# A four-layer encoder step on eight cores: who writes the state rows, how many tiles end a block, and which PSUM banks and weight slots come next

**Trace summary.** The page is one execution under the profiler, slowest core; times in us unless marked ns, Lnnn a source line. Parts: engine busy times, 40 slices in busy tenths (PEclk is TensorE's granted clock), DMA queues, the critical chain, the costliest instruction groups (busy, mean ns, idle before and its releaser), DMA issues.

```text
span 3230.8 us, 44736 instructions; the slowest of 8 cores (3200.6 to 3230.8 us)
## 1 busy us (share of the span) xinstructions
PE 2864.7 (89%) x14528; PEld 1437.1 (44%) x14528; DVE 1813.5 (56%) x2092; ACT 1301.3 (40%) x2046; POOL 1202.9 (37%) x1761
## 2 busy tenths in 40 slices
PE   4799999888999789988889989988898988997888
PEld 2453344454355334445436434445444533444543
DVE  3456664565356566466436667546634766745653
ACT  4564332343266444234227544323324643423332
POOL 2345432333255444233235634323314654422321
PEclk7777789999999999999999989999999998999999
DMA  8329464733633766653370658483346094736321
GB/s 187 77 61 227 105 115 110 150 60 53 146 78 61 208 131 107 148 106 60 79 178 1 163 145 148 98 166 59 59 111 126 13 230 106 140 97 133 60 53 69
DMA packets 223189, 357.49 MB, mean 111 GB/s; under 512 B 143664, under 2 KB 144560, under 8 KB 222960
## 3 DMA queue, kind: packets, MB, share of 16 engines
q0 software_dynamic: 45504, 164.12, 30.4%
q1 hardware_dynamic: 177456, 190.50, 21.3%
HBM read 415.79 MB, written 69.84 MB: 150 GB/s over the span
## 4 chain that ended last, share of the span: by engine, by line
PE 48%; DVE 19%; issue 14%; ACT 8%; POOL 7%; DMA 3%; DVEq 0%; POOLq 0%; ACTq 0%; SPq 0%
PE psum_all L600 20%; PE psum_all L620 13%; PE psum_all L533 12%; DVE sb_r L972 8%; ACT sb_r L792 6%; DVE sb_tp L880 2%; POOL sb_ss L1086 2%; POOL sb_r L1189 2%; DVE sb_r L954 2%; DVE sb_r L976 2%; POOL sb_x L1095 2%; DMA sb_h<-sb_hs 1%; DVE sb_hs L872 1%; PE psum_all L575 1%; DVE sb_r L958 1%
## 5 line engine op out<-in xcount | busy, mean ns | idle before, releaser
L637 PE MATMUL psum_all<-sb_h,sb_w 128*128 128x370 bf16 x4224 | 703.0, 324 | 121.6 <-DVE sb_r L976 115.0
L1189 POOL TENSOR_TENSOR sb_r<-sb_r 128x1024 bf16<-128x1024 f32 (+1 forms) x176 | 428.5, 2435 | 1015.2 <-DVE sb_r L976 576.2
L620 PE MATMUL psum_all<-sb_h,sb_w 128*128 128x512 bf16 x2816 | 671.7, 403 | 75.8 <-DVE sb_r L958 36.4
L600 PE MATMUL psum_all<-sb_w,sb_r 128*128 128x512 bf16 (+1 forms) x2992 | 664.7, 383 | 31.6 <-DVE sb_r L976 31.6
L637 PEld LDWEIGHTS psum_all<-sb_h,sb_w 128*128 128x128 bf16 x4224 | 407.1, 99 | 417.3 <-issue 192.3
L533 PE MATMUL psum_all<-sb_h,sb_w 128*128 128x368 bf16 (+2 forms) x3072 | 537.7, 333 | 45.1 <-DMA sb_h<-sb_hs 22.9
L620 PEld LDWEIGHTS psum_all<-sb_h,sb_w 128*128 128x128 bf16 x2816 | 286.0, 102 | 459.2 <-issue 221.8
L600 PEld LDWEIGHTS psum_all<-sb_w,sb_r 128*128 128x128 bf16 (+1 forms) x2992 | 289.7, 99 | 405.5 <-issue 79.0
L880 DVE SCALAR_TENSOR_TENSOR sb_tp<-psum_all,sb_ss,sb_g 128x1024 f32<-128x1024 f32 (+1 forms) x136 | 174.4, 1282 | 431.6 <-POOL sb_ss L1086 431.6
L533 PEld LDWEIGHTS psum_all<-sb_h,sb_w 128*128 128x128 bf16 x3072 | 310.9, 103 | 231.5 <-issue 48.5
L972 DVE SCALAR_TENSOR_TENSOR sb_r<-psum_all,sb_vec,sb_r 128x1104 f32<-128x1104 f32 (+2 forms) x220 | 246.3, 1136 | 261.0 <-ACT sb_r L792 261.0
(11 more groups left out here) (69 smaller groups left out, 2266.6 us busy)
## 6 DMA issues: line engine op xcount, KB each, us to landing
sb_w<-wts POOLq DMA_DIRECT2D x312, 512.0 KB, 9.7
res<-sb_x SPq DMA_DIRECT2D x112, 512.0 KB, 3.5
sb_x<-res SPq DMA_DIRECT2D x112, 512.0 KB, 5.1
sb_x<-xp SPq DMA_DIRECT2D x32, 512.0 KB, 5.9
sb_g<-gains SPq DMA_DIRECT2D x17, 512.0 KB, 7.8
yp<-sb_x SPq DMA_DIRECT2D x16, 512.0 KB, 2.9
sb_h<-sb_hs SPq DMA_TRANSPOSE x130, 3.2
res<-sb_x SPq DMA_DIRECT2D x7, 256.0 KB, 3.3
```

The source lines that it names most:

```text
L600: m = pe.i.matmul(bank(2 * k + hf, 0, 512, p), src[kt].ap(a - base, a - base + p), w.ap(c0, c0 + 512), start=kt == 0, stop=kt == NPAIR - 1)
L620: m = pe.i.matmul(bank(ua_pair[l, i, t_] * 2 + c, 0, 512), w.ap(c0, c0 + 128), hv[kt].ap(512 * c, 512 * c + 512), start=kt == 0, stop=kt = ...
L637: m = pe.i.matmul(bank(k, 0, 370), w.ap(c0, c0 + 128), hv[kt].ap(a - 2, a + 368), start=kt == 0, stop=kt == KT - 1)
L1189: pool.i.tensor_tensor(dst, b_r[:, g:g + n], b_r[:, v:v + n], ALU.mult).then_inc(P_GATE.h, P_GATE.up((l, blk, i)))
```

**Old kernel.**

| what | value |
|---|---|
| median of 3 runs | 3212.51 us |
| profiled execution: own time, span of its slowest core (core 4) | 3232.35 us, 3230.8 us |
| spans of the cores of the profiled execution | 3200.6 to 3230.8 us |
| mean granted TensorE clock, cores 0 to 3 and 4 to 7 (medians) | 0.959, 0.939 |
| TensorE busy | 2864.7 us, 89% |
| VectorE, ScalarE, GpSimd busy | 1813.5, 1301.3, 1202.9 us |
| up b, older taps on VectorE (L972 and L976, 176 halves) | 246.3 and 246.2 us |
| up b, newest tap on ScalarE (L792) | 6% of the chain that ended last |
| TensorE waits in up a for VectorE's taps (L620) | 36.4 us |
| TensorE waits in up a for turned tiles, weights, norms (L620) | 15.5, 14.6, 9.0 us |
| TensorE waits in the output product for norms (L575) | 11.4 us |

**Task.**

```python
def layer(x, ...):                       # D_MODEL 1024, D_FF 2816, DEPTH 4
    z = rmsnorm(x, g_pre_mix) @ w_in     # 2048 columns: v | B | C | u
    ya = pool_mix(trailing_means(v) - v) * pool_scale    # windows 2, 4, 8, 16
    yb = B * dwconv3_causal(C * u)
    mix = concat(head_rmsnorm(ya), head_rmsnorm(yb)) @ w_out
    x = x + rmsnorm(mix, g_post_mix)
    h = rmsnorm(x, g_pre_ffn)
    g, v = split(dwconv3_causal(h @ w_up))   # 3 taps; the 64-frame group starts from 2 state rows
    f = (silu(g) * v) @ w_down
    return x + rmsnorm(f, g_post_ffn)
# outputs: final rmsnorm of x, and the last rows of v, C*u and h @ w_up as new states
```

**Modification.** The change has six parts. (1) In up b the two state rows are written into PSUM by ScalarE, just before it reads the tail rows, and not by VectorE. (2) Each block's down product ends with one tile and not with two tiles interleaved unit by unit; tile 16 moves to the front of block b. (3) Up b begins at bank 6, and the down tiles of block b take bank pairs 1, 2, 3, 0, 1, 2, 0, 1, 3. (4) A weight unit takes the slot that is read out next, where before unit q took slot q mod 12. (5) The post-norm roots of the 12 burst tiles are taken on ScalarE (Ln, then Exp). (6) In z, the pool mix of the part before comes after the third product and not the second, and the mean squares after the fourth; in up a the order of norms, adds and gates on VectorE and GpSimd changes; the queue of x transfers turns a tile before it loads the next one.

```diff
-    return [(l - 1, "d", 15 + p)] if p < 2 else []
+    return [(l - 1, "d", 15)] if p == 1 else []
...
+DA_TILES = tuple(range(8))
+DB_TILES = (16,) + tuple(range(8, 16))
+DB_PAIRS = (1, 2, 3, 0, 1, 2, 0, 1, 3)
...
+def slots_of_units():
+    read = []
+    for l in range(L):
+        z = [unit_no(l, "z", i) for i in range(8)]
+        ua = [unit_no(l, "ua", i) for i in range(NPAIR)]
+        read += z + ua[:NT - BURST] + [unit_no(l, "o", i) for i in range(4)] + ua[NT - BURST:]
+        read += [unit_no(l, "da", i) for i in range(NPAIR // 2)]
+        read += [unit_no(l, "ub", i) for i in range(NPAIR)] + [unit_no(l, "db", i) for i in range(NPAIR // 2)]
+    slot = list(range(NSLOT))
+    for q in range(NSLOT, L * NU):
+        slot.append(slot[read[q - NSLOT]])
+    return read, slot
...
-                up_banks[i, t_] = [(3 * (2 * i + t_) + b) % 8 for b in range(3)]
+                up_banks[i, t_] = [(6 + 3 * (2 * i + t_) + b) % 8 for b in range(3)]
...
-                        if p and m == 1:
+                        if p and m == 2:
                             pool_mix(l, p - 1)
-                        if p and m == 2:
-                            mean_squares(l, p - 1)
+                    if p:
+                        mean_squares(l, p - 1)
...
-                for t in range(6):
-                    down_products([(l, "d", t)], [k], False)
+                for t in DA_TILES:
+                    down_product((l, "d", t), k, t == DA_TILES[-1])
                     k = (k + 1) % 4
-                down_products([(l, "d", 6), (l, "d", 7)], [k, (k + 1) % 4], True)
...
-                k = 0
-                for t in range(8, 15):
-                    down_products([(l, "d", t)], [k], False)
-                    k = (k + 1) % 4
-                down_products([(l, "d", 15), (l, "d", 16)], [k, (k + 1) % 4], True)
+                for t, k in zip(DB_TILES, DB_PAIRS):
+                    down_product((l, "d", t), k, t == DB_TILES[-1])
...
 # ScalarE, in the squares of burst tiles
+                if rooted(u, "post")[0] is A_TRT:
+                    root(u, "post")
...
 # ScalarE, up_taps_b
-                act.wait_ge(D_ST, (l, i, t_))
                 so = (l * 44 + jt) * 4
                 base = up_banks[i, t_][2] * PBANK + 210
+                act.wait_ge(S_IN[2], 0)
+                act.i.activation(out=ps[:, base + 94:base + 96], in_=b_uo[:, so + 2:so + 4],
+                                 func=AF.Copy).then_inc(A_ST.h, A_ST.up((l, i, t_)))
+                act.wait_ge(A_ST, (l, i, t_))
...
 # VectorE, up b
-                    for t_ in range(2):
-                        sample_state(l, i, t_)
-                        up_older_taps_b(l, i, t_)
...
+                    up_older_taps_b(l, i, 0)
+                    if i == 0:
+                        pre_norm((l, "d", DA_TILES[-1]))
+                    up_older_taps_b(l, i, 1)
...
 # GpSimd, weights
-                        pool.wait_ge(*release[q - NSLOT])
-                    k = q % NSLOT
+                        pool.wait_ge(*release[READ[q - NSLOT]])
+                    k = W_SLOT[q]
...
 # GpSimd, burst
-                root((l, "o", 0), "post")
-                add((l, "o", 0))
-                root((l, "o", 1), "post")
+                root((l, "o", 0), "pre")
                 add((l, "o", 1))
-                root((l, "o", 0), "pre")
                 for t in range(2, BURST):
-                    root((l, "o", t), "post")
+                    root((l, "o", t - 1), "pre")
                     add((l, "o", t))
-                    root((l, "o", t - 1), "pre")
```

More of the change, by code:

```diff
@@ L206, in norm_order @@
             us += ua_late(l, i)
[L207 to L211, removed]
+        us += [(l, "d", t) for t in DA_TILES + DB_TILES[:-1]]
+    return us + [(L - 1, "d", DB_TILES[-1])]
 NORMS = norm_order()
 NORM_AT = {u: i for i, u in enumerate(NORMS)}
-POSTS = [(l, k, t) for l in range(L) for k in "od" for t in range(NT)]
+POSTS = [(l, k, t) for l in range(L) for k in "od" for t in (range(NT) if k == "o" else DA_TILES + DB_TILES)]
 POST_AT = {u: i for i, u in enumerate(POSTS)}
@@ L238, in unit_no @@
     return l * NU + {"z": 0, "o": 8, "ua": 12, "da": 34, "ub": 45, "db": 67}[kind] + i
+def slots_of_units():
[10 more added lines that the diff above has]
+    return read, slot
+READ, W_SLOT = slots_of_units()
 def unit_source(q):
@@ L311, in build_nc @@
         A_SSQ = sem("token_squares")
-        A_TR0 = sem("token_log")
+        A_TLN = sem("token_log")
         A_TRT = sem("token_root")
@@ L316, in build_nc @@
         A_SILU = sem("silu_done")
+        A_ST = sem("state_in_psum")
         D_INIT = sem("constants_set")
@@ L437, in added, with rooted @@
             return (P_ADD, u) if u[1] == "o" and u[2] % 2 else (D_ADD, u)
+        def rooted(u, which):
+            if u[0] == "i" or (u[1] == "o" and u[2] < BURST and which == "post"):
+                return A_TRT, (u, which)
+            return P_RT, (u, which)
         def by_pe(u):
@@ L527, in z_product @@
                 own(m, *((A_Z, (l, p, 0)), (A_Z, (l, p, 1)), (D_CU, (l, p)), (D_MB, (l, p)))[m])
-                pe.wait_ge(W_IN[q % NSLOT], q)
+                pe.wait_ge(W_IN[W_SLOT[q]], q)
                 h_ready(l, "z", a, a + n)
-                w = wslot[q % NSLOT]
+                w = wslot[W_SLOT[q]]
                 for kt in range(KT):
@@ L580, in out_product, with down_product @@
                         release[unit_no(l, "o", ui)] = (O_MM, u)
[L582 to L589, removed]
+            def down_product(u, k, give_back):
+                l, _, t = u
+                blk, src, base = ("a", act_a, 0) if t < 8 else ("b", act_b, HB)
+                a, p = tile_col(t)
+                pairs_of[u] = k
+                own(2 * k, D_POST, u)
+                own(2 * k + 1, D_POST, u)
                 for ui in range(NPAIR // 2):
                     q = unit_no(l, "d" + blk, ui)
[L592 to L603, removed]
+                    pe.wait_ge(W_IN[W_SLOT[q]], q)
+                    w = wslot[W_SLOT[q]]
+                    for kt in (2 * ui, 2 * ui + 1):
+                        pe.wait_ge(P_GATE, (l, blk, kt))
+                        for hf in range(2):
+                            c0 = kt % 2 * D + hf * 512
+                            m = pe.i.matmul(bank(2 * k + hf, 0, 512, p), src[kt].ap(a - base, a - base + p),
+                                            w.ap(c0, c0 + 512), start=kt == 0, stop=kt == NPAIR - 1)
                     if give_back and ui < NPAIR // 2 - 1:
@@ L606, in down_products @@
                         release[q] = (D_UNIT, q)
-                    elif give_back:
-                        release[q] = (O_MM, us[-1])
+                m.then_inc(O_MM.h, O_MM.up(u))
+                if give_back:
+                    release[q] = (O_MM, u)
             def up_product_a(l, i, t_):
@@ L681, in run_pe, with root @@
                     up_product_b(l, i, 1)
-                k = 0
-                for t in range(8, 15):
-                    down_products([(l, "d", t)], [k], False)
-                    k = (k + 1) % 4
-                down_products([(l, "d", 15), (l, "d", 16)], [k, (k + 1) % 4], True)
+                for t, k in zip(DB_TILES, DB_PAIRS):
+                    down_product((l, "d", t), k, t == DB_TILES[-1])
         ua_pair = {}
         def run_act(act):
+            def root(u, which):
+                p = rows(u)
+                c = 2 if which == "post" else 0
+                act.wait_ge(D_INIT, 0)
+                act.wait_ge(A_SSQ, (u, which))
+                act.i.activation(out=ss(u, c + 1, p), in_=ss(u, c, p), func=AF.Ln,
+                                 bias=epsv.ap(0, 1, p)).then_inc(A_TLN.h, A_TLN.up((u, which)))
+                act.wait_ge(A_TLN, (u, which))
+                act.i.activation(out=ss(u, c + 1, p), in_=ss(u, c + 1, p), func=AF.Exp,
+                                 scale=-0.5).then_inc(A_TRT.h, A_TRT.up((u, which)))
             def squares_post(u):
@@ L710, in squares_pre @@
                                  scale=1.0 / 32, accum_out=ss(u, 0, p)).then_inc(A_SSQ.h, A_SSQ.up((u, "pre")))
[L711 to L718, removed]
+                if rooted(u, "pre")[0] is A_TRT:
+                    root(u, "pre")
             def turned_copy(u, k):
@@ L837, in run_act @@
                         squares_pre(u)
-                for t in range(6):
+                for t in DA_TILES[:-1]:
                     squares_post((l, "d", t))
                     squares_pre((l, "d", t))
-                squares_post((l, "d", 6))
-                squares_post((l, "d", 7))
+                squares_post((l, "d", DA_TILES[-1]))
                 for i in range(NPAIR):
                     up_taps_b(l, i, 0)
+                    if i == 0:
+                        squares_pre((l, "d", DA_TILES[-1]))
                     up_taps_b(l, i, 1)
                     silu(l, "b", i)
-                    for u in ub_late(l, i):
```

(93 more changed lines are left out.)

17 lines of the change are left out of this document (3 added, 14 removed).

**Estimate beforehand.** TensorE, busy for 89% of the span, sets the time, and idle time before its matmuls can be won. Gains of 219 us less 15 us for late weights leave about 205 us: 3008 us, between 2950 and 3085.

**Effect.** The edit saved 10.5% of the run time.

The kernel after takes 2880.82 us, median of its runs, against 3219.16 us for the kernel before in the same comparison. The ratio is 0.8948, with a 95% interval of 0.8906 to 0.899: the change takes away a little over a tenth. The profiled execution took 2873.24 us; the spans of its cores are 2853.9 to 2871.7 us. Executions in which one die ran at a visibly lower clock count in the medians but are left out of the ratios and stages; that leaves two runs for the z-order experiment and one for the last one.

What follows compares the result with a forecast made beforehand.

Steps and rivals of the forecast that it cites:

- the price of a wait: In front of TensorE's matmuls: the change can win the recorded idle time, most of the 219 us sum.
- Up b, forecast 100 us: Up b: with the state copy on ScalarE, the newest tap overlaps VectorE's work; 100 of 115.0 us of waits return.
- Down b, forecast 42 us: Start of down b: free banks and work during the last gate return 30 us, faster matmuls after the wait 12 us.
- z, forecast 22 us in sum: In z: last tile on banks not used first gives 17 us, later pool mixing 20 us; late weights cost 15 us.
- Late weights, forecast 15 us: Start of z: one last tile returns weight units later, so z may start late in three layers, a loss of 15 us.
- Burst and up a, forecast 40 us: Burst, up a and weight slots: 40 of their 87 us of recorded waits come back.
- The other side, ScalarE on the cycle of up b: Up b: state write and wait make ScalarE the limit, half a microsecond more per half; about 3290 us, chance of slower 0.03.

Runs made afterwards that it cites:

- the z-order experiment: Kernel before with only z's pool mix moved after the third product and mean squares after the fourth: 3178.2 and 3190.91 us, against 3214.54 us.
- the last one: Kernel before with only the new weight slots, burst post-norm roots on ScalarE, up a order and x-transfer queue order: 3164.02 us, against 3210.4 us.

**Why the direction was right and the size too small.**

The prediction said 3008 us, 205 us less than the kernel before; the kernel took 2880.82 us. The main cause of the gain is the one it named. Before, VectorE copied two state columns for each half of up b, and did so in its queue behind the older taps of the half before. ScalarE's newest tap had to wait for that copy, so ScalarE and VectorE worked in series, and the last of it held TensorE's next bank. With only this copy moved to ScalarE, the kernel took 0.9566 of its time, and up b on core 0 fell from 824.6 to 692.4 us. With everything else of the change in place and one added wait that restores the order but not VectorE's work, the time went back up by 154 us, to 3035.09 us. So it was the order, worth 132.2 us in up b, and not VectorE's load, which would be worth 26 us (176 copies of 0.15 us).

**The step that failed: the price of a wait.** The sum took the idle time that the list of waits records as all that a wait costs, and added 12 us for slower matmuls in one place only. On core 0, idle time (span less TensorE's busy time) fell from 408.6 to 165.1 us, 243.5 us, where the sum had about 192; TensorE's busy time for the same matmuls fell from 2795.9 to 2692.5 us, another 103.4 us, where the sum had 12. So about 91 us of the miss are busy time, which the sum put at nothing outside down b, and about 51 us are idle time, most of it in z, up b and up a. Three things make a wait dearer than its row:

- A stop costs more than its gap. In up b, with the old order put back by one added wait and the clock at 1.00, 42 waits a layer added 172.27 - 165.86 = 6.4 us of busy time to their recorded idle time, 0.15 us each.
- The clock was lower around the long waits. Up b was granted 0.98 in layer 1 before and 1.00 after, and its busy time fell by 10.0 us, of which the stops explain 6.4. The lower clock stood around the two longest waits, of 5.73 and 3.79 us, as the rows below show; the waits of 0.33 to 0.83 us in the rest of up b left it at 1.00. The start of down b shows the same, below.
- Waits shorter than a matmul is drawn with are in no row. In z, 0.23 us between two mean-square matmuls was in no row of the list; over the 96 pairs of the four layers on core 0, the later mean squares took away 12.2 us of this kind.

TensorE in up b of layer 1, on core 0, before: the two long waits, and the stretch with them beside the rest of the stage (the first decimal number after the matmul count is the granted clock):

```profile
1355.55 9.83 PE L637 MATMUL psum_all<-sb_h,sb_w 128*128 128x370 bf16 x48 [5.73 <-DVE sb_r L976]
1369.17 13.12 PE L637 MATMUL psum_all<-sb_h,sb_w 128*128 128x370 bf16 x72 [3.79 <-DVE sb_r L976]
```

```profile
1333.66:1382.62 48.96, 38.47 (x217) 0.90 0.83 167
1382.62:1535.38 152.76, 134.71 (x824) 1.00 0.36 59
```

TensorE's first matmuls of down b in layer 1, on core 0, before (start, us, matmuls, idle before):

```profile
1543.66 6.69 PE L600 MATMUL psum_all<-sb_w,sb_r 128*128 128x512 bf16 x21 [8.28 <-DVE sb_r L976]
```

And after:

```profile
1375.13 9.68 PE L620 MATMUL psum_all<-sb_w,sb_r 128*64 128x512 bf16 x44
1384.97 9.23 PE L620 MATMUL psum_all<-sb_w,sb_r 128*128 128x512 bf16 x42 [0.16 <-issue]
```

Behind the wait of 8.28 us, 21 matmuls took 0.32 us each on average; the weight loads of the first ones started 0.43 us apart, which is 512 columns at the lower level of 1.2 GHz. From the end of up b to 1550.35 us the granted clock was 0.66, and in the rest of the stage 1.00. Without the wait, matmuls of both shapes took 0.22 us each. In the Trainium skill, TensorE: Matmul & The Clock Gate, "What's actually happening" describes two states of the array's clock, 1.2 GHz when it has been idle and 2.4 GHz when it has been busy. The trace agrees on both levels, with 0.43 and 0.22 us.

Term by term, on core 0:

- **Up b, forecast 100 us, measured 155.6 us.** The mechanism was right, the size was not: it read 0.43 us of wait for each half, but the row's mean is 115.0 / 156 = 0.74 us, and the slower matmuls were put at nothing. The move alone gave 132.2 us. Most of the rest fits the start of up b, which the prediction left out: with the new banks and one last tile alone, up b became 8 us shorter in layer 1.
- **Down b, forecast 42 us, measured 49.4 us.** About right: 30 us for the waits and 12 for the matmuls after them; TensorE's idle time there fell by about 32 us and its busy time by 17. With the banks and last tiles alone, down b in layer 1 went from 98.05 to 86.92 us.
- **z, forecast 22 us in sum (17 for the banks, 20 for the later pool mix, 15 lost to late weights), measured 75.2 us.** This was the worst term: about 43 us of it are idle time and 33 are busy time, at a granted clock of 0.97 before and 1.00 after in layer 1. The later pool mix and mean squares alone gave z 45.4 us on core 0, twice the 23.3 us by which their row fell, at a clock that stayed at 0.96; the whole kernel kept 24 to 36 us of that.
- **Late weights, forecast 15 us.** TensorE waited 15.4 us for weight units in z on the slowest core, and 3.6 us on core 0. With one last tile and the new banks alone it waited 7.7 us on core 4, against 1.6 before, so the waits do come with these parts.
- **Burst and up a, forecast 40 us, measured 64.2 us.** Up a gave 57.8 of it, with TensorE's waits for VectorE's taps (44.2 us on core 0 before) and for weights (22.4 us) gone, while those for the norms of output tiles rose from 12.9 to 27.7 us. Slots, roots and order alone brought up a in layer 1 from 199.56 to 189.36 us.
- **The other side, ScalarE on the cycle of up b.** It did not come near: after, ScalarE waits 1.29 us for TensorE before a state write, and VectorE waits for ScalarE with time to spare.

The parts nearly add up: 140 us for the move alone and 102 us for tiles and banks (by their ratios, of 3214.54 us), 24 to 36 us for the z order, 46 us for slots, roots and order, together 312 to 324 us of the 338 that the ratio of 0.8948 makes of the same time. What each of the three extra costs is worth over the whole kernel was not separated.

**What to carry to other kernels.**

Look at what a small instruction stands behind in its engine's queue, not at its size: a 0.15 us copy whose consumer is another engine can put two engines in series, and here the engine that needs the result could do it itself. When pricing waits of TensorE, do not take the idle row for the whole price (here two stages gained 1.4 and 1.9 times what their rows lost), and read the stage's busy time beside a stage of the same matmuls that runs without stops. Give the first tile of a stage banks that have long been free, and work that does not need the last result of the stage before.

**What the runs showed of the hardware that was not expected.**

In the burst and in up a, GpSimd's add of an odd tile, or its product of g and v, now runs at the same time as some of VectorE's pre-norms, and the pre-norm stands still meanwhile. The timeline of the burst after, core 1 (start, us, engine, line):

```profile
931.84 2.34 POOL L1105 TENSOR_TENSOR sb_x<-sb_x,sb_tp 128x1024 f32<-128x1024 f32 x1
...
931.98 3.29 DVE L892 SCALAR_TENSOR_TENSOR sb_hs<-sb_x,sb_ss,sb_g 128x1024 bf16<-128x1024 f32 x1 [5.30 <-POOL sb_ss L1096]
...
937.71 1.28 DVE L892 SCALAR_TENSOR_TENSOR sb_hs<-sb_x,sb_ss,sb_g 128x1024 bf16<-128x1024 f32 x1
```

The same instruction takes 1.28 us alone and 3.29 us beside the add. It ends 1.09 us after the add does, so it hardly ran until then. Its mean rose from 1301 to 1815 ns, 246.8 instead of 176.8 us in all: 37 of its 136 runs now take over 1.6 us, 16 of them in the bursts and 20 in up a, where 4 did before; 24 of the 37 stand beside the add and 12 beside the product. It goes the other way too: in the 12 cases where the pre-norm started 0.23 us before the product, it kept its 1.27 us, and the product took 3.26 us instead of 2.34. VectorE's taps of up a, which read PSUM, were not held up: L974 took 1.28 us beside GpSimd's add or product (63 times) and without them. What this cost the kernel was not tried. In the Trainium skill, SBUF — State Buffer, "Terms" says that VectorE and GpSimd share a pair of SBUF ports which one holds for a whole instruction while the other stands still. The trace agrees, with 3.29 us against 1.28 us.
